# Four FFNs of a two-block model: high and low parts of some matmul operands interleaved in pairs, element by element

## The chip, the cores and the metric

The kernel runs on one core of a Trainium2 chip. The metric is the device time of one execution in microseconds (us), from the kernel's start to its end; every profile below is of one execution of the whole program.

## The reference

Two blocks of a model run one after the other on 512 tokens of width 1024, in float32. What matters here is the first block, which holds four feed-forward layers (FFNs) of width 2816:

```python
def swiglu(x, w_gate, w_up, w_down):
    return (jax.nn.silu(x @ w_gate) * (x @ w_up)) @ w_down

for l in range(DEPTH):                       # DEPTH = 2
    h = rmsnorm(x, ffn1_norm[l])
    x = x + 0.5 * swiglu(h, ffn1_w_gate[l], ffn1_w_up[l], ffn1_w_down[l])
    ...                                      # a mixer: pooling, Fourier, attention
    h = rmsnorm(x, ffn2_norm[l])
    x = x + 0.5 * swiglu(h, ffn2_w_gate[l], ffn2_w_up[l], ffn2_w_down[l])
return rmsnorm(x, final_norm)
```

The second block (an attention mixer, a mixture of experts, a recurrent mixer, a second mixture of experts) is not touched.

## The kernel before

The program calls its stages in the order of the reference: `ffn1_0`, `mixer_0`, `ffn2_0`, `ffn1_1`, `mixer_1`, `ffn2_1`, then `nsa`, `moe_0`, `hgrn` and `moe_1`. Stages do not overlap. "First FFN" below is `ffn1_0`, "second" is `ffn2_0`, "third" is `ffn1_1`, "fourth" is `ffn2_1`.

To keep float32 accuracy with matmuls of the type fp32r (four bytes an element), each operand is split in two: a high part, which is the value as fp32r rounds it, and a low part, which is the value less its high part. A product is then three matmuls into one PSUM bank: high by high, high by low, low by high (`split_matmul`, L117 to L119). The first argument after the output is the stationary operand, which a weight load puts into TensorE before each matmul; the last one is the moving operand, which streams through it, 512 columns at a time.

In an FFN the hidden width is cut into 22 tiles of 128 (`NFT`). For tile n, `gate_up(n, slot)` does 2 x 8 x 3 = 48 matmuls: the weights of tile n are stationary, the normed rows (`norm.high`, `norm.low`, `h_high` and `h_low` in the profile) are moving. The weights have two slots: those of even tiles lie in `w0` (a buffer that lives through the whole program, `w` in the profile), those of odd tiles in `gate_up_high` and `gate_up_low`. After each two tiles `down(c, ...)` does 8 x 2 x 3 = 48 matmuls with the hidden activations stationary and the down weights (`down_high`, `down_low`, four slots) moving. So TensorE's order is gate_up, gate_up, down, 48 matmuls each, 11 times.

ScalarE makes the high parts with a copy (rows L199, gate and up weights L469, down weights L484, hidden activations L486), VectorE the low parts with a subtraction that reads the raw value and the high part (rows L205, weights L530 and L550, hidden activations L553). VectorE also multiplies silu(gate) by up (L543) and adds the result of `down` to x (L567). The raw weights come from HBM through SP's queue into two buffers each.

Two other places of the program are mentioned later. In `hgrn`, ScalarE (L2119, L2120) and VectorE (L2265) work on a tile `m = slot(u)...rearrange("p (n a i) -> p a n i", a=2, i=size)` with `size` going through 1, 2, 4 to 64 for each head: `m[:, 0]` takes `size` neighbouring elements and skips the next `size`. In `nsa`, L1444 has as its moving operand `cT[:, a, :, 2 * j:2 * j + 16 * (NCMP - 1) + 1:16]`, float32 elements that lie 16 elements apart; in the mixer, L1002 is a matmul of the same kind (64 output partitions, the two halves in turn) with a contiguous moving operand.

Of the kernel before, what the change touches and what calls it, by code (L numbers as in the profile page):

```python
# [8 lines left out]
F32R = mybir.dt.float32r  # L9
# [4 lines left out]
SEQ, DM, DFF, EPS = 512, 1024, 2816, 1e-6  # L14
P = 128
TT = SEQ // P
KT = DM // P
# [97 lines left out]
def split_matmul(pe, out, lhsT, rhs, first, last):  # L115

    pe.matmul(out, lhsT[0], rhs[0], start=first, stop=False)  # L117
    pe.matmul(out, lhsT[0], rhs[1], start=False, stop=False)  # L118
    return pe.matmul(out, lhsT[1], rhs[0], start=False, stop=last)  # L119
# [174 lines left out]
def sum_modulation(pe, chip, ada_acc, bank, summed):  # L294

    for j in range(3 * KT):
        for part in range(2):
            rows, at = slice(64 * part, 64 * part + 64), j * P + 64 * part
            last = pe.matmul(bank[rows, j:j + 1], ada_acc[:, at:at + 64], chip.ones[:, 0:1], start=True, stop=True)
    last.then_inc(summed, 1)  # L300
# [14 lines left out]
NCHUNK = NFT // 2  # L315


def ffn(chip, name, which, gain, next_chunk, before=None, final=False):

# [6 lines left out]
    with Scope(nc, name) as s:  # L328
        s.sb("held_for_ada_acc", [P, 3 * DM])
        ada_acc = chip.ada_acc  # L330
        gate_up_ps = [s.ps(f"gate_up{i}", [P, SEQ]) for i in range(4)]
        down_ps = [s.ps(f"down{i}", [P, SEQ]) for i in range(4)]
        norm = SplitNorm(chip, s, down_ps)

        hid_high = [s.sb(f"hid_high{i}", [P, SEQ], F32R) for i in range(4)]
        hid_low = [s.sb(f"hid_low{i}", [P, SEQ], F32R) for i in range(4)]
        norm.allocate(s)
        raw_gu = [s.sb(f"raw_gate_up{i}", [P, 2, KT, P]) for i in range(2)]
        raw_d = [s.sb(f"raw_down{i}", [P, DM]) for i in range(2)]

        gu_high, gu_low = [[w0.rearrange("p (m k n) -> p m k n", m=2, k=KT), s.sb(what, [P, 2, KT, P], F32R)]
                           for w0, what in ((chip.w0_high, "gate_up_high"), (chip.w0_low, "gate_up_low"))]
        d_high = [s.sb(f"down_high{i}", [P, DM], F32R) for i in range(4)]
        d_low = [s.sb(f"down_low{i}", [P, DM], F32R) for i in range(4)]
        silu_gate = [s.sb(f"silu_gate{i}", [P, SEQ]) for i in range(2)]
        product = [s.sb(f"product{i}", [P, SEQ]) for i in range(2)]
        gu_loaded = [s.sem(f"gate_up_loaded{i}") for i in range(2)]
# [19 lines left out]
        @block.sync  # L367
        def _(sp):
            def load(n, slot, again, reused=True):
                if again and reused:  # L370
                    sp.wait_ge(gu_ready, n - 2)
                if again or slot == 1:
                    sp.dma_start(raw_gu[slot][:, :, :, :], gate_up_dram[base + n]).then_inc(gu_loaded[slot], 16)
                if again:
                    sp.wait_ge(d_ready, n - 1)
                sp.dma_start(raw_d[slot][:, :], down_dram[base + n]).then_inc(d_loaded[slot], 16)

            def load_ada(k, slot, again):
                if again:
                    sp.wait_ge(ada_added, k - 1)  # L380
                sp.dma_start(ada_w[slot][:, :], ada_dram[which * KT + k]).then_inc(ada_loaded[slot], 16)

            load(0, 0, False)
            load(1, 1, False)
            load_ada(0, 0, False)
            load_ada(1, 1, False)
            load(2, 0, True, False)
            load(3, 1, True)
            with sp.Fori(1, KT // 2) as i:
                load(4 * i, 0, True)  # L390
                load(4 * i + 1, 1, True)
                load_ada(2 * i, 0, True)
                load(4 * i + 2, 0, True)
                load(4 * i + 3, 1, True)
                load_ada(2 * i + 1, 1, True)
            with sp.Fori(2 * KT, NFT - 1, 2) as n:
                load(n, 0, True)
                load(n + 1, 1, True)
            sp.wait_ge(gu_ready, NFT - 2)
            sp.dma_start(raw_gu[0][:, :, :, :].rearrange("p m k n -> p (m k n)"), next_chunk).then_inc(gu_loaded[0], 16)  # L400
            if final:
                sp.wait_ge(d_ready, NFT - 1)
                sp.dma_start(final_row, chip.dram["final_row"]).then_inc(final_loaded, 16)

        @block.tensor
        def _(pe):
            if before is not None:
                sum_modulation(pe, chip, ada_acc, gate_up_ps[3], before_summed)
            norm.turn_first(pe)
            if before is not None:  # L410
                pe.wait_ge(before_ready, 1)

            def gate_up(n, slot, again=True):
                first = not again and slot == 0
                if not first:
                    pe.wait_ge(gu_ready, n)
                if again:
                    pe.wait_ge(product_ready, n - 1)
                for m in range(2):
                    for k in range(KT):  # L420
                        if first and m == 0:
                            norm.row(pe, k)
                        last = split_matmul(pe, gate_up_ps[2 * slot + m][:, :],
                                            (gu_high[slot][:, m, k, :], gu_low[slot][:, m, k, :]),
                                            (norm.high[:, k, :], norm.low[:, k, :]), k == 0, k == KT - 1)
                        if first and m == 0:
                            norm.turn_next(pe, k)
                last.then_inc(gate_up_done, 1)

            def down(c, slots, again=True):  # L430
                pe.wait_ge(d_ready, 2 * (c + 1))
                pe.wait_ge(hid_ready, 2 * (c + 1))
                for o in range(8):
                    if again or o >= 4:
                        pe.wait_ge(x_added, 8 * c + o - 3)
                    t, half = o // 2, o % 2
                    tokens, cols = slice(t * P, (t + 1) * P), slice(half * 512, (half + 1) * 512)
                    for i, f in enumerate(slots):
                        last = split_matmul(pe, down_ps[o % 4][:, :], (hid_high[f][:, tokens], hid_low[f][:, tokens]),
                                            (d_high[f][:, cols], d_low[f][:, cols]), i == 0, i == 1)  # L440
                    last.then_inc(down_done, 1)

            gate_up(0, 0, False)
            gate_up(1, 1, False)
            gate_up(2, 0)
            gate_up(3, 1)
            down(0, (0, 1), False)
            gate_up(4, 0)
            gate_up(5, 1)
            down(1, (2, 3))  # L450
            with pe.Fori(1, NCHUNK // 2) as i:
                gate_up(4 * i + 2, 0)
                gate_up(4 * i + 3, 1)
                down(2 * i, (0, 1))
                gate_up(4 * i + 4, 0)
                gate_up(4 * i + 5, 1)
                down(2 * i + 1, (2, 3))
            down(NCHUNK - 1, (0, 1))
            if final:
                pe.wait_ge(ada_added, KT)  # L460
                sum_modulation(pe, chip, ada_acc, gate_up_ps[0], ada_summed)
# [2711 lines left out]
def program(nc, dram, out):  # L3173
    with ExitStack() as ctx:
        chip = Chip(nc, ctx, dram)

        def ffn_chunk(which):
            return dram["ffn_gate_up"][which * NFT].rearrange("p m k n -> p (m k n)")

        start(chip, ffn_chunk(0))  # L3180
        for l in range(2):
            ffn(chip, f"ffn1_{l}", l, chip.gain("ffn1_norm", l), dram["mix_w"][l, 0, :, 0:2048], before=2 if l == 1 else None)
            mixer(chip, f"mixer_{l}", l, 0.8 - 0.6 * math.exp(-0.3 * l), ffn_chunk(2 + l), before=l)
            ffn(chip, f"ffn2_{l}", 2 + l, chip.gain("ffn2_norm", l), ffn_chunk(1) if l == 0 else dram["nsa_w"][4, :, 0:2048],
                final=l == 1)
        nsa(chip)
        moe(chip, "moe_0", 0, dram["hgrn_w"][4, :, 0:2048])
        hgrn(chip)
        moe(chip, "moe_1", 1, out=out)
# [152 lines left out]
```

## Time and profile before

| | us |
|---|---|
| median of 3 runs (lowest, highest) | 3271.49 (3269.2, 3275.09) |
| the profiled execution's own time | 3274.21 |
| its span, first to last instruction | 3272.3 |
| TensorE matmuls busy | 3160.9 (97%) |
| VectorE busy | 2027.1 (62%) |
| ScalarE busy | 1435.3 (44%) |

In the profile, PE is TensorE's matmuls, PEld its weight loads, DVE VectorE, ACT ScalarE. A matmul's listed duration runs from its start to a modelled end and overlaps the next one; the distance from start to start tells what it takes in a stream. `a<-b,c` means that tile a is written from b and c; for a matmul b is the moving and c the stationary operand.

### The profile page before, as it was taken

The page shows a single profiled execution, that of the slowest core. Times are in us where ns is not written, and L with a number is a line of the kernel's source. Part 1 is how long each engine was busy: PE and PEld are TensorE (multiplying, and loading weights), DVE is VectorE, ACT ScalarE, POOL GpSimd, SP SyncE. Part 2 cuts the span into 40 slices and gives each one's busy share as a digit, 9 for nine tenths or more (in the row PEclk, how much of TensorE's full clock was granted, in tenths as well). Part 3 has the DMA queues.
Part 4 walks back from the last instruction along what each step waited for, and adds up shares of the span by engine and source line. Part 5 has one row for each costly group of instructions (what it writes and reads, how often), then busy time and mean ns, then how long its engine had stood idle before and what let it go on. Part 6 is the DMA issues. An engine that isn't in the chain of part 4 may idle for free. (4 is left out here: it accounts for less than half of the span.)

```text
span 3272.3 us, 43486 instructions
## 1 busy us (share of the span) xinstructions
PE 3160.9 (97%) x17052; PEld 2524.4 (77%) x17052; DVE 2027.1 (62%) x2706; ACT 1435.3 (44%) x1938; POOL 331.3 (10%) x266
## 2 busy tenths in 40 slices
PE   7999999999999999999999999899999989999998
PEld 6888886788888888867788878556688867777887
DVE  4554527455555554436555554564899957868997
ACT  4222326322233222325322232373588747646885
POOL 0000000000000000000000000252142500002324
PEclk9999999999999999999999999899999999999999
DMA  4332321343323332333433223300899941119998
GB/s 181 149 150 100 120 91 54 134 156 135 115 90 142 154 135 96 121 141 23 174 142 147 106 92 130 84 1 27 334 413 413 350 119 65 67 50 399 415 412 303
DMA packets 100003, 534.00 MB, mean 163 GB/s; under 512 B 22000, under 2 KB 23024, under 8 KB 51456
## 3 DMA queue, kind: packets, MB, share of 16 engines
q1 hardware_dynamic: 89472, 494.01, 40.1%
q0 software_dynamic: 6624, 24.12, 2.6%
q10 hardware_dynamic: 3744, 13.63, 1.0%
q8 instruction: 110, 1.80, 0.2%
q14 instruction: 53, 0.43, 0.0%
HBM read 510.66 MB, written 31.02 MB: 166 GB/s over the span
## 5 line engine op out<-in xcount | busy, mean ns | idle before, releaser
L479 ACT ACTIVATE ffn_silu_gate<-ffn_gate_up 128x512 f32<-128x512 f32 x88 | 52.6, 598 | 941.5 <-PE ffn_gate_up L119 941.5
L543 DVE TENSOR_TENSOR ffn_product<-ffn_silu_gate,ffn_gate_up 128x512 f32<-128x512 f32 x88 | 60.5, 688 | 546.8 <-ACT ffn_silu_gate L479 546.8
L2958 DVE TENSOR_TENSOR moe_low<-moe_raw,moe_high 128x2048 fp32r<-128x2048 f32 x144 | 344.7, 2413 | 19.5 <-ACT moe_high L2826 18.8
L2826 ACT ACTIVATE moe_high<-moe_raw 128x2048 fp32r<-128x2048 f32 x144 | 274.2, 1917 | 12.4 <-PE moe_bank L119 10.3
L117 PE MATMUL ffn_gate_up<-ffn_h_high,w 128*128 128x512 f32 x704 | 276.6, 393 | 0.0
L117 PE MATMUL ffn_down<-ffn_down_high,ffn_hid_high 128*128 128x512 f32 x704 | 274.1, 389 | 0.7 <-DVE x_tok L567 0.7
L118 PE MATMUL ffn_gate_up<-ffn_h_low,w 128*128 128x512 f32 x704 | 274.5, 390 | 0.0
L119 PE MATMUL ffn_gate_up<-ffn_h_high,w 128*128 128x512 f32 x704 | 274.4, 390 | 0.0
L118 PE MATMUL ffn_down<-ffn_down_low,ffn_hid_high 128*128 128x512 f32 x704 | 273.9, 389 | 0.0
L119 PE MATMUL ffn_down<-ffn_down_high,ffn_hid_low 128*128 128x512 f32 x704 | 273.9, 389 | 0.0
L117 PE MATMUL ffn_gate_up<-ffn_h_high,ffn_gate_up_high 128*128 128x512 f32 x704 | 273.9, 389 | 0.0
L118 PE MATMUL ffn_gate_up<-ffn_h_low,ffn_gate_up_high 128*128 128x512 f32 x704 | 273.9, 389 | 0.0
L119 PE MATMUL ffn_gate_up<-ffn_h_high,ffn_gate_up_low 128*128 128x512 f32 x704 | 273.9, 389 | 0.0
L567 DVE SCALAR_TENSOR_TENSOR x_tok<-ffn_down,x_tok 128x512 f32<-128x512 f32 x352 | 231.5, 686 | 65.5 <-PE ffn_down L119 62.1
L1399 POOL MEMSET nsa_k_tok<- 128x1984 f32 x1 | 1.8, 1752 | 2080.0 <-PE nsa_bank L1486 2080.0
L117 PE MATMUL moe_bank<-moe_high,moe_xT_high 128*128 128x512 f32 x384 | 154.4, 402 | 0.0
L117 PEld LDWEIGHTS ffn_down<-ffn_down_high,ffn_hid_high 128*128 128x128 f32 x704 | 132.2, 188 | 28.8 <-DVE x_tok L567 1.5
L119 PEld LDWEIGHTS ffn_gate_up<-ffn_h_high,w 128*128 128x128 f32 x704 | 132.5, 188 | 27.7
L118 PEld LDWEIGHTS ffn_gate_up<-ffn_h_low,ffn_gate_up_high 128*128 128x128 f32 x704 | 132.2, 188 | 27.5
L118 PEld LDWEIGHTS ffn_down<-ffn_down_low,ffn_hid_high 128*128 128x128 f32 x704 | 132.2, 188 | 27.5
L118 PEld LDWEIGHTS ffn_gate_up<-ffn_h_low,w 128*128 128x128 f32 x704 | 132.7, 188 | 26.8
L119 PEld LDWEIGHTS ffn_down<-ffn_down_high,ffn_hid_low 128*128 128x128 f32 x704 | 132.2, 188 | 27.4
(645 smaller groups left out, 7256.2 us busy)
## 6 DMA issues: line engine op xcount, KB each, us to landing
moe_raw<-in_moe_w SPq DMA_DIRECT2D x192, 1024.0 KB, 8.5
ffn_raw_gate_up<-in_ffn_gate_up SPq DMA_DIRECT2D x85, 1024.0 KB, 5.6
ffn_ada_w<-in_ada_w SPq DMA_DIRECT2D x32, 1536.0 KB, 6.7
ffn_raw_down<-in_ffn_down SPq DMA_DIRECT2D x88, 512.0 KB, 3.5
mixer_w_raw<-in_mix_w SPq DMA_DIRECT2D x22, 1024.0 KB, 5.0
hgrn_w_raw<-in_hgrn_w SPq DMA_DIRECT2D x19, 1024.0 KB, 5.0
nsa_w_raw<-in_nsa_w SPq DMA_DIRECT2D x13, 1024.0 KB, 5.0
moe_y<-moe_y ACTq DMA_DIRECT2D x26, 512.0 KB, 7.9
```

Source lines behind the costliest of these rows:

```text
L117: pe.matmul(out, lhsT[0], rhs[0], start=first, stop=False)
L118: pe.matmul(out, lhsT[0], rhs[1], start=False, stop=False)
L119: return pe.matmul(out, lhsT[1], rhs[0], start=False, stop=last)
L479: act.activation(silu_gate[slot][:, :], gate_up_ps[2 * slot][:, :], ACT.Silu).then_inc(silu_done, 1)
L543: dve.tensor_tensor(product[slot][:, :], silu_gate[slot][:, :], gate_up_ps[2 * slot + 1][:, :], ALU.mult)\
L567: dve.scalar_tensor_tensor(out=xs, in0=down_ps[o % 4][:, :], scalar=0.5, in1=xs, op0=ALU.mult, op1=ALU.add).then_inc(x_added, 1)
L1399: pool.memset(cmp_bias, MASKED).then_inc(bias_filled, 1)
L2826: act.activation(high[n % SPLITS][:, :, :], raw[n % RAWS][:, :, :], ACT.Copy).then_inc(high_ready, 1)
L2958: dve.tensor_tensor(low[n % SPLITS][:, :, :], raw[n % RAWS][:, :, :], high[n % SPLITS][:, :, :].bitcast(FP32), ALU.subtract)\
```

## The change

`ffn` gets an argument `paired`. A helper `pair_of` allocates one tile with a last axis of two, and gives two views of it: element 0 of each pair and element 1. Where it is used, the high parts are the elements 0 and the low parts the elements 1, so that neighbouring elements of either part lie 8 bytes apart instead of 4. Sizes, instructions, their order and their waits stay as they are.

- first FFN, `paired="rows"`: `norm.high` and `norm.low` (moving operands of all its gate and up matmuls)
- second FFN, `paired="gate_up"`: `gate_up_high` and `gate_up_low` (stationary operands of the gate and up matmuls of odd tiles)
- third FFN: nothing
- fourth FFN, `paired="down"`: `down_high` and `down_low` in all four slots (moving operands of all its down matmuls)

A fourth value, `"halves"`, is in the code, but no call uses it.

```diff
-def ffn(chip, name, which, gain, next_chunk, before=None, final=False):
+def ffn(chip, name, which, gain, next_chunk, before=None, final=False, paired=None):
...
-        norm.allocate(s)
+        def pair_of(what, shape):
+            pair = s.sb(what, shape + [2], F32R)
+            at = [slice(None)] * len(shape)
+            return pair[tuple(at + [0])], pair[tuple(at + [1])]
+
+        if paired == "rows":
+            norm.allocate(s, *pair_of("h_pair", [P, KT, SEQ]))
+        else:
+            norm.allocate(s)
...
-        gu_high, gu_low = [[w0.rearrange("p (m k n) -> p m k n", m=2, k=KT), s.sb(what, [P, 2, KT, P], F32R)]
-                           for w0, what in ((chip.w0_high, "gate_up_high"), (chip.w0_low, "gate_up_low"))]
-        d_high = [s.sb(f"down_high{i}", [P, DM], F32R) for i in range(4)]
-        d_low = [s.sb(f"down_low{i}", [P, DM], F32R) for i in range(4)]
+        if paired == "gate_up":
+            gu_1 = pair_of("gate_up_pair", [P, 2, KT, P])
+        else:
+            gu_1 = [s.sb(what, [P, 2, KT, P], F32R) for what in ("gate_up_high", "gate_up_low")]
+        gu_high, gu_low = [[w0.rearrange("p (m k n) -> p m k n", m=2, k=KT), w1]
+                           for w0, w1 in zip((chip.w0_high, chip.w0_low), gu_1)]
+        if paired == "down":
+            d_high, d_low = zip(*[pair_of(f"down_pair{i}", [P, DM]) for i in range(4)])
+        else:
+            d_high = [s.sb(f"down_high{i}", [P, DM], F32R) for i in range(4)]
+            d_low = [s.sb(f"down_low{i}", [P, DM], F32R) for i in range(4)]
...
-            ffn(chip, f"ffn1_{l}", l, chip.gain("ffn1_norm", l), dram["mix_w"][l, 0, :, 0:2048], before=2 if l == 1 else None)
+            ffn(chip, f"ffn1_{l}", l, chip.gain("ffn1_norm", l), dram["mix_w"][l, 0, :, 0:2048], before=2 if l == 1 else None,
+                paired="rows" if l == 0 else None)
...
-                final=l == 1)
+                final=l == 1, paired="gate_up" if l == 0 else "down")
```

## Rows read from the trace of the kernel before

**Rows 1.** The page's head and its part 1: busy us (share) xinstructions.

```profile
span 3272.3 us, 43486 instructions
...
PE   3160.9 (97%) x17052; PEld 2524.4 (77%) x17052; DVE 2027.1 (62%) x2706; ACT 1435.3 (44%) x1938; POOL 331.3 (10%) x266
```

**Rows 2.** Busy time by stretch: the first, the second and the fourth FFN.

```profile
core 0: us, PE busy (x) PEld busy (x) DVE busy (x) ACT busy (x) POOL busy (x), PEclk, DMA share, GB/s
22.00:388.00 366.00, 364.12 (x1654) 301.30 (x1653) 190.54 (x194) 101.76 (x108) 0.00 (x0) 1.00 0.32 125
607.00:969.00 362.00, 361.73 (x1603) 299.44 (x1602) 188.81 (x191) 101.19 (x106) 0.00 (x0) 1.00 0.33 126
1562.00:1928.00 366.00, 364.97 (x1697) 302.11 (x1695) 191.96 (x200) 103.55 (x113) 0.00 (x0) 1.00 0.33 125
```

**Rows 3.** TensorE's waits, 0 to 400 us: total, times, longest.

```profile
PE ffn_down L117 <- DVE x_tok L567: 0.2, 1, 0.2
```

**Rows 4.** Timeline in the first FFN: start, duration, engine, line.

```profile
99.78 0.39 PE L117 MATMUL ffn_gate_up<-ffn_h_high,ffn_gate_up_high 128*128 128x512 f32 x1
...
100.23 0.39 PE L119 MATMUL ffn_gate_up<-ffn_h_high,ffn_gate_up_low 128*128 128x512 f32 x1
100.24 0.19 PEld L117 LDWEIGHTS ffn_gate_up<-ffn_h_high,ffn_gate_up_high 128*128 128x128 f32 x1
100.46 0.39 PE L117 MATMUL ffn_gate_up<-ffn_h_high,ffn_gate_up_high 128*128 128x512 f32 x1
...
111.34 0.39 PE L117 MATMUL ffn_down<-ffn_down_high,ffn_hid_high 128*128 128x512 f32 x1
```

**Rows 5.** Groups of TensorE by shape, first FFN (22 to 388 us), four of nine.

```profile
L117 PE MATMUL ffn_gate_up<-ffn_h_high,w 128*128 128x512 f32 x176 | 69.2, 393 | 0.0
L118 PE MATMUL ffn_gate_up<-ffn_h_low,w 128*128 128x512 f32 x176 | 68.7, 390 | 0.0
...
L117 PE MATMUL ffn_down<-ffn_down_high,ffn_hid_high 128*128 128x512 f32 x176 | 68.6, 390 | 0.2 <-DVE x_tok L567 0.2
L118 PE MATMUL ffn_down<-ffn_down_low,ffn_hid_high 128*128 128x512 f32 x176 | 68.5, 389 | 0.0
```

**Rows 6.** Timelines of plain float32 matmuls: contiguous (L1024, L1002), 16 elements apart (L1444).

```profile
486.96 13.47 PE L1024 MATMUL mixer_bank<-mixer_w_raw,mixer_af 128*128 128x512 f32 x31
...
481.89 1.09 PE L1002 MATMUL mixer_bank<-mixer_w_raw,mixer_af 128*64 128x128 f32 x16
...
1994.63 7.25 PE L1444 MATMUL nsa_bank<-nsa_cT,nsa_qT 128*64 128x124 f32 x64
```

**Rows 7.** Timeline of `hgrn`'s first head: size 1, then size 64.

```profile
2695.30 0.69 DVE L2265 TENSOR_TENSOR hgrn_decayed<-hgrn_decayed,hgrn_kq 128x512 f32<-128x512 f32 x1 [0.23 <-ACT hgrn_decayed L2120]
...
2705.42 0.69 DVE L2265 TENSOR_TENSOR hgrn_decayed<-hgrn_decayed,hgrn_kq 128x512 f32<-128x512 f32 x1
...
2694.51 0.45 ACT L2119 ACTIVATE hgrn_decayed<-hgrn_decayed 128x256 f32<-128x256 f32 x1 [1.72 <-DVE hgrn_decayed L2258]
...
2703.08 0.40 ACT L2119 ACTIVATE hgrn_decayed<-hgrn_decayed 128x256 f32<-128x256 f32 x1
```

**Rows 8.** Weight loads of 64 and of 128 columns: durations min/median/max in ns.

```profile
L1002 PEld LDWEIGHTS mixer_bank<-mixer_w_raw,mixer_af x64: 133/137/138, 481.9 to 1438.6; 128*64 128x64 f32 x64
...
L118 PEld LDWEIGHTS ffn_gate_up<-ffn_h_low,ffn_gate_up_high x704: 187/188/188, 36.0 to 1901.9; 128*128 128x128 f32 x176
```

**Rows 9.** The splitting instructions: durations min/median/max in ns, all four FFNs.

```profile
L469 ACT ACTIVATE ffn_gate_up_high<-ffn_raw_gate_up x44: 1905/1917/1923, 28.6 to 1871.5; 128x2048 fp32r<-128x2048 f32 x44
...
L530 DVE TENSOR_TENSOR ffn_gate_up_low<-ffn_raw_gate_up,ffn_gate_up_high x44: 2281/2283/2294, 30.6 to 1873.5; 128x2048 fp32r<-128x2048 f32 x44
...
L484 ACT ACTIVATE ffn_down_high<-ffn_raw_down x88: 1038/1047/1053, 38.5 to 1903.3; 128x1024 fp32r<-128x1024 f32 x88
...
L550 DVE TENSOR_TENSOR ffn_down_low<-ffn_raw_down,ffn_down_high x88: 1210/1218/1227, 40.9 to 1908.9; 128x1024 fp32r<-128x1024 f32 x88
...
L205 DVE SCALAR_TENSOR_TENSOR ffn_h_low<-ffn_down,cols,ffn_h_high x32: 750/751/752, 20.8 to 1568.2; 128x512 fp32r<-128x512 f32 x32
```

More of the change, by code:

```diff
@@ L422, in gate_up @@
                             norm.row(pe, k)
-                        last = split_matmul(pe, gate_up_ps[2 * slot + m][:, :],
-                                            (gu_high[slot][:, m, k, :], gu_low[slot][:, m, k, :]),
-                                            (norm.high[:, k, :], norm.low[:, k, :]), k == 0, k == KT - 1)
+                        bank, rows = gate_up_ps[2 * slot + m][:, :], (norm.high[:, k, :], norm.low[:, k, :])
+                        if paired == "halves":
+                            bank, *rows = [ap.rearrange("p (a t) -> p t a", a=2) for ap in (bank, *rows)]
+                        last = split_matmul(pe, bank, (gu_high[slot][:, m, k, :], gu_low[slot][:, m, k, :]),
+                                            rows, k == 0, k == KT - 1)
                         if first and m == 0:
```

## The prediction

> **What bounds the kernel now.** I read the page's head first: TensorE's matmuls are busy 97% of a span of 3272.3 us [rows 1]. A matmul's listed time overlaps the next one, so a share of 97% alone does not prove that TensorE sets the pace. The second view is therefore the busy time by stretch for the three FFNs that the change touches: TensorE is busy 364.1 of 366, 361.7 of 362 and 365.0 of 366 us, VectorE a little over half, ScalarE under 30% [rows 2]. The third is TensorE's waits: in the first 400 us, behind the very first wait, it waited once for VectorE, for 0.2 us [rows 3]. So in an FFN nothing feeds TensorE too late, and the stage lasts as long as its matmuls take in a row.
>
> What one takes is read from the timeline, start to start. From 99.78 to 111.34 us there are 51 matmuls: 11.56 / 51 = 226.7 ns each, in gate and up and in down alike [rows 4]. A weight load begins when the matmul before begins (100.24 against 100.23), lasts 0.19 us and lies wholly under it; the matmul that uses it starts at 100.46.
>
> **The change, part by part.** No instruction, wait or DMA is added, removed or moved. What changes is the distance between neighbouring elements, 8 bytes instead of 4, in three kinds of access: moving reads, stationary reads, and the reads and writes of the engines that split.
>
> *How many.* The groups of an FFN have 176 matmuls each [rows 5]; six of them are gate and up, three are down. Rows in the first FFN: 6 x 176 = 1056 moving reads become strided. Down weights in the fourth: 3 x 176 = 528. Odd gate and up weights in the second: three groups, 528 weight loads.
>
> *A moving read.* The trace has no fp32r matmul with elements 8 bytes apart. It has two plain float32 kinds of one form that differ in this: L1002 reads contiguously, 15 starts in 1.09 - 0.27 = 0.82 us, 55 ns for 128 columns or 0.43 ns a column; L1444 reads elements 64 bytes apart, 63 starts in 7.25 - 0.40 = 6.85 us, 108.7 ns for 124 columns or 0.877 ns [rows 6] (0.27 and 0.40 being one matmul's own listed time). Both send their results to the two halves of the partitions in turn, and the halves run side by side: L1024, on all partitions, takes (13.47 - 0.59) / 30 = 429 ns for 512 columns, 0.84 ns a column, twice L1002's. So in one half a column takes 0.85 ns when contiguous and 1.75 ns when far apart. Elements far apart thus double the time of a read.
>
> Now the number that decides for me: the fp32r stream takes 226.7 / 512 = 0.443 ns a column, so four neighbouring elements take 1.77 ns. That is the 1.75 ns which L1444 pays for a single far element. I read both as one price: about 1.76 ns for each fetch of a group of four neighbouring elements, whether four or one of them are used. This is an inference, not a row. It gives for elements 8 bytes apart, two useful ones to a group, 0.885 ns a column and 453 ns a matmul, 226.7 more than now. Plain float32 would not notice that (it takes 0.84 ns a column anyway), fp32r, which goes at 0.443, would.
>
> The bounds: below, nothing, if the second element of a group keeps the stream going; a little above, 429 ns (+202), if a strided fp32r column costs what a plain float32 one costs; above, every strided element pays L1444's 1.75 ns, 512 x 1.75 = 896 ns (+669). A gain is excluded: nothing is read in fewer steps. I take +226.7, since it follows from the two rows that agree.
>
> The Trainium skill speaks against this. Its page "SBUF — State Buffer" (the box on SBUF cachelines, under the port swizzle) says that SBUF has 16-byte lines and that two accesses to a line suffice for full bandwidth; elements 8 bytes apart make exactly two. By it the three edits cost nothing and the time stays 3271.5 us. L1444's 64 bytes agree with the rule, and so do the 8-byte rows of `hgrn`; no row here shows a matmul that streams at 0.443 ns a column under it.
>
> *A stationary read.* A load of 64 columns takes 137 ns, one of 128 takes 188 [rows 8]: 51 ns for 64 columns, 0.8 ns a column, 102 ns of streaming and some 86 fixed. At 1.76 ns for two useful elements, 128 columns need 113 ns, 11 more. The load begins with the matmul before and the next matmul starts 226.7 ns later, so 39 ns are free: cost nothing. Bound above: streaming doubles, the load takes 290 ns, and the 34 ns between its end and the matmul [rows 4] stay: 324 - 226.7 = 97 ns, times 528 = 51 us; if the 34 ns can be used up, 63 ns and 33 us. I take nothing, because 0.8 ns a column is slow enough for two elements per fetch.
>
> *The splits.* Reads and writes 8 bytes apart are in the trace: in `hgrn` at size 1, VectorE takes 0.69 us as at size 64, with both inputs and the output strided; ScalarE 0.45 against 0.40 for 256 elements [rows 7]. So VectorE pays nothing, ScalarE up to 0.2 ns an element: a gate-and-up copy 1.92 to 2.3 us, a down copy 1.05 to 1.25 [rows 9]. I cost this at nothing. What hides it: a weight slot is free for two blocks of 48 matmuls, 2 x 48 x 226.7 ns = 21.8 us, before TensorE needs it again, and its copy and subtraction take 1.92 + 2.28 us. Bound above, doubled: 11 subtractions of 2.28 us in the second FFN or 22 of 1.22 us in the fourth, 25 or 27 us on a VectorE that is idle for over 170 of 366 us. Without cover, that is what they would cost. Only the first FFN's opening has VectorE and TensorE taking turns (8 subtractions of 0.75 us); doubled it is at most 6 us, and slower matmuls there hide more of it.
>
> *The sum.* 1056 x 226.7 = 239.4 us in the first FFN, nothing in the second, 528 x 226.7 = 119.7 us in the fourth: 359.1 us. The span becomes 3272.3 + 359.1 = 3631.4, and with the 1.9 us that the profiled execution has around its span 3633.3. That execution was 2.7 us above the median of the runs, so I predict 3630 us. With 202 ns a matmul it is 3272 + 320 = 3592; with the dearest weight load 3630 + 51 = 3681.
>
> **The rivals.**
>
> *Strided moving reads are free.* The two elements of a group follow so fast that 0.443 ns a column holds. For it: `hgrn`'s rows show no cost at 8 bytes on VectorE and little on ScalarE. Against it: those engines take over 0.8 ns an element, half the pace in question, and ScalarE, the faster of the two, already shows a little. It decides wherever a group can be fetched in 0.89 ns instead of 1.76. Not slower than before: 3271.5 us. It is also the way in which the change would do nothing. The rule cited above from the Trainium skill ("SBUF — State Buffer", SBUF cachelines) is this rival.
>
> *Only the weight loads cost.* Moving reads are free and the load outgrows its 226.7 ns: 3272 + 33 to 51 = 3305 to 3323 us. Against it: the load's own pace is the slower one.
>
> *Every strided element pays a fetch of its own.* 1584 x 669 ns = 1060 us, 4331 us. Against it: VectorE at 8 bytes would show it, and does not.
>
> *Part of the price.* A read-ahead that runs under the weight load or the gap between matmuls could hide some of it: anything from 3325 to 3590 us. No row speaks for it.
>
> **How the numbers follow.** Half pace, with or without the dear weight load, 3592 to 3681 us: 0.77. Free: 0.15. Part of the price: 0.04. Weight loads alone: 0.02. Every element: 0.02. The range must hold 0.8: the first case and most of "part", 3400 to 3690 us; the likeliest case's own range is 3592 to 3681. What differs by under 0.2% (6.5 us) can't be told from no change here. Slower holds all but the free case, and 0.01 of that: 0.85; same 0.14; faster 0.01, for a free change that lands on the lucky side.
>
> **What the profile after would show.** If I am right, the first FFN lasts some 600 us in place of 366: its gate and up matmuls start 453 ns apart and its down matmuls 227; the fourth FFN lasts some 485 us, with down 453 apart; the second and third are as they were; weight loads of the odd tiles in the second take under 227 ns; VectorE's splits keep their durations. If the moving reads are free, all starts stay 227 ns apart. If the weight loads cost, the odd tiles of the second FFN alone stretch. What would make the prediction wrong is the inference of one price per group of four: it rests on 1.77 and 1.75 ns being the same thing.

## The result and the profile after

| | before | after |
|---|---|---|
| median of 4 runs, us (lowest, highest) | 3273.18 (3269.2, 3275.09) | 3635.27 (3629.85, 3650.19) |
| ratio after / before, 95% interval | | 1.1107 (1.1086, 1.1128) |
| profiled execution, us; its span | its span: [rows 1] | 3629.85; 3627.9 |
| first FFN, first to last matmul start, us | 362.25 | 599.85 |
| second and third FFN (they follow each other), same | 730.09 | 735.56 |
| fourth FFN, same | 362.44 | 480.95 |

The three lower rows are read from the timelines: the first start of a 512-column matmul of the stage against its last (21.60 and 621.45 us for the first FFN after). They grew by 237.6, 5.5 and 118.5 us, 361.6 together; the medians differ by 362.1. The kernel before has one run more here than in the table ahead of the prediction.

Part 1 of the page, after:

```profile
PE 3519.9 (97%) x17052; PEld 2558.8 (71%) x17052; DVE 2030.1 (56%) x2706; ACT 1436.9 (40%) x1938; POOL 330.9 (9%) x266
```

Against [rows 1] each engine has as many instructions as before. TensorE's busy time grew by 359 us, VectorE's by 3 and ScalarE's by 1.6.

Busy time by stretch, the first to the fourth FFN after, columns as in [rows 2]:

```profile
22.00:628.00 606.00, 604.33 (x1704) 324.11 (x1704) 192.79 (x201) 102.13 (x111) 0.00 (x0) 1.00 0.20 77
840.00:1210.00 370.00, 368.83 (x1616) 305.06 (x1616) 192.45 (x198) 105.76 (x111) 0.00 (x0) 1.00 0.33 128
1210.00:1560.00 350.00, 348.83 (x1625) 290.14 (x1626) 180.39 (x187) 97.92 (x105) 0.00 (x0) 0.99 0.35 135
1800.00:2290.00 490.00, 487.72 (x1682) 315.52 (x1684) 201.25 (x213) 108.90 (x119) 0.00 (x0) 0.99 0.25 98
```

TensorE is still busy from end to end of each FFN, at a granted clock of 0.99 to 1.00, its upper level (2.4 GHz); VectorE and ScalarE do what they did in more time. So the time is in the matmuls, not in a wait or the clock.

Timelines: the first and the last of 48 matmuls in a row, for gate and up of the first FFN, of an odd tile of the second, and down of the fourth:

```profile
142.81 0.64 PE L117 MATMUL ffn_gate_up<-ffn_h_pair,ffn_gate_up_high 128*128 128x512 f32 x1
...
164.12 0.63 PE L119 MATMUL ffn_gate_up<-ffn_h_pair,ffn_gate_up_low 128*128 128x512 f32 x1
...
879.36 0.40 PE L117 MATMUL ffn_gate_up<-ffn_h_high,ffn_gate_up_pair 128*128 128x512 f32 x1
...
890.33 0.40 PE L119 MATMUL ffn_gate_up<-ffn_h_high,ffn_gate_up_pair 128*128 128x512 f32 x1
...
2026.21 0.62 PE L117 MATMUL ffn_down<-ffn_down_pair,ffn_hid_high 128*128 128x512 f32 x1
...
2047.50 0.63 PE L119 MATMUL ffn_down<-ffn_down_pair,ffn_hid_low 128*128 128x512 f32 x1
```

From start to start: 21.31 / 47 = 453.4 ns with the rows in pairs and 21.29 / 47 = 453.0 with the down weights in pairs, where [rows 4] had 226.7 (most of the tiles are at 453, some at 451). With only the stationary weights in pairs it is 10.97 / 47 = 233.4 ns. All other tiles stay at 226.6 to 227.5, but for the first tile of each FFN, which waits for its rows before the change too, and one down block of the second FFN (233.3).

Durations (min/median/max, ns) of the load and the splits that touch the paired weights of the second FFN:

```profile
L117 PEld LDWEIGHTS ffn_gate_up<-ffn_h_high,ffn_gate_up_pair x176: 192/193/194, 857.1 to 1186.6; 128*128 128x128 f32 x176
...
L486 ACT ACTIVATE ffn_gate_up_pair<-ffn_raw_gate_up x11: 2042/2062/2071, 849.9 to 1155.6; 128x2048 fp32r<-128x2048 f32 x11
L547 DVE TENSOR_TENSOR ffn_gate_up_pair<-ffn_raw_gate_up,ffn_gate_up_pair x11: 2284/2284/2293, 851.9 to 1158.1; 128x2048 fp32r<-128x2048 f32 x11
```

A load takes 193 ns in place of 188 [rows 8]. VectorE's subtractions have their old durations [rows 9]; ScalarE's copy rose from 1917 to 2062 ns, 0.07 ns an element (the down weights' copy in the fourth FFN from 1047 to 1130, 0.08). In the first FFN TensorE waited for VectorE once, for 17.9 us at the very start; before the change that wait was 18.5 us.

### The profile page after: what moved, and what is told of

Its sections match the earlier page's. It is cut to its first block and busy times, and to the rows that moved or that the text cites. A ratio compares the mean times of both kernels' runs of the same rounds, so it can differ in the third digit from the quotient of the medians.

```text
span 3627.9 us, 43486 instructions
## 1 busy us (share of the span) xinstructions
PE 3519.9 (97%) x17052; PEld 2558.8 (71%) x17052; DVE 2030.1 (56%) x2706; ACT 1436.9 (40%) x1938; POOL 330.9 (9%) x266
## 5 line engine op out<-in xcount | busy, mean ns | idle before, releaser
L117 PE MATMUL ffn_gate_up<-ffn_h_high,w 128*128 128x512 f32 x528 | 208.2, 394 | 0.0
L118 PE MATMUL ffn_gate_up<-ffn_h_low,w 128*128 128x512 f32 x528 | 206.2, 390 | 0.0
L119 PE MATMUL ffn_gate_up<-ffn_h_high,w 128*128 128x512 f32 x528 | 206.2, 390 | 0.0
L119 PE MATMUL ffn_down<-ffn_down_high,ffn_hid_low 128*128 128x512 f32 x528 | 205.6, 389 | 0.0
L118 PE MATMUL ffn_down<-ffn_down_low,ffn_hid_high 128*128 128x512 f32 x528 | 205.6, 389 | 0.0
L119 PE MATMUL moe_bank<-moe_high,moe_xT_low 128*128 128x512 f32 x384 | 150.3, 391 | 0.0
L118 PE MATMUL moe_bank<-moe_low,moe_xT_high 128*128 128x512 f32 x384 | 149.8, 390 | 0.0
L118 PE MATMUL ffn_gate_up<-ffn_h_low,ffn_gate_up_high 128*128 128x512 f32 x352 | 137.0, 389 | 0.0
L117 PE MATMUL ffn_gate_up<-ffn_h_high,ffn_gate_up_high 128*128 128x512 f32 x352 | 137.0, 389 | 0.0
L119 PE MATMUL ffn_gate_up<-ffn_h_high,ffn_gate_up_low 128*128 128x512 f32 x352 | 137.0, 389 | 0.0
L547 DVE TENSOR_TENSOR w<-ffn_raw_gate_up,w 128x2048 fp32r<-128x2048 f32 x44 | 100.8, 2291 | 48.8 <-ACT w L486 48.8
```

The lines of the kernel that those rows point to most:

```text
L547: dve.tensor_tensor(gu_low[slot][:, :, :, :], raw_gu[slot][:, :, :, :], gu_high[slot][:, :, :, :].bitcast(FP32), ALU.subtract).then_inc(gu ...
```

## The experiments

Each kernel is the changed one with the calls and layouts named (the ninth is the kernel before). "Rows" are the moving operands of gate and up, "pace" is the distance from start to start over 48 matmuls. Below, "off by two" and the like count elements of 4 bytes.

**1. Other distances, all FFNs.** The first FFN's rows get one element in every four (16 bytes), the third's alternate in runs of four high and four low, the fourth's in runs of two, and the second's odd weights (stationary) are 16 bytes apart.

```diff
+    elif how == "every4":
+        T = s.sb("h_laid", [P, KT // 2, SEQ, 4], F32R)
+        parts = [[T[:, k // 2, :, 2 * (k % 2) + c] for k in range(KT)] for c in range(2)]
...
+    elif how in ("twos", "fours", "fours_off"):
+        n, off = (2, 0) if how == "twos" else (4, 2 if how == "fours_off" else 0)
+        T = s.sb("h_laid", [P, KT * SEQ * 2 + 4], F32R)
+        U = T[:, off:off + KT * SEQ * 2].rearrange("p (k a c b) -> p k a c b", k=KT, c=2, b=n)
+        parts = [[U[:, k, :, c, :] for k in range(KT)] for c in range(2)]
...
+        elif paired == "gate_up_every4":
+            gu_1 = s.sb("gate_up_laid", [P, KT, P, 4], F32R)[:, :, :, :].rearrange("p k n (c m) -> p c m k n", c=2)
```

> Rows of the first FFN 16 bytes apart (every fourth element), rows of the third in fours (four high, four low), rows of the fourth in twos (two high, two low), odd gate and up weights of the second 16 bytes apart. Theory (a fetch brings an aligned group of four elements and takes 1.76 ns, so a matmul costs the groups that it touches): gate and up matmuls start 512 x 1.76 = 901 ns apart in the first FFN, 227 in the third, 451 in the fourth; the second FFN's odd weight loads stream 128 x 1.76 = 225 ns instead of 102, last some 311 ns, and their matmuls start about 345 ns apart. In all 3272 + 712 + 62 + 0 + 237 = 4283 us. Rival A (any step that is not to the neighbour costs a second cycle, whatever its size): 451 in the first, 283 in the third, 339 in the fourth, odd tiles of the second 233; about 3690 us. Rival B (two neighbours suffice for full pace, wherever they lie): 451 or more in the first, 227 in the third and in the fourth.

Measured: 3797.65 us (one run; the kernel before 3274.31). Timelines, first and last of 48: one in four, stationary one in four (with one load inside), runs of four, runs of two:

```profile
90.27 0.66 PE L156 MATMUL ffn_gate_up<-ffn_h_laid,ffn_gate_up_high 128*128 128x512 f32 x1
...
111.95 0.66 PE L158 MATMUL ffn_gate_up<-ffn_h_laid,ffn_gate_up_low 128*128 128x512 f32 x1
...
965.67 0.40 PE L156 MATMUL ffn_gate_up<-ffn_h_high,ffn_gate_up_laid 128*128 128x512 f32 x1
...
966.14 0.31 PEld L156 LDWEIGHTS ffn_gate_up<-ffn_h_high,ffn_gate_up_laid 128*128 128x128 f32 x1
...
966.38 0.40 PE L156 MATMUL ffn_gate_up<-ffn_h_high,ffn_gate_up_laid 128*128 128x512 f32 x1
...
976.72 0.39 PE L158 MATMUL ffn_gate_up<-ffn_h_high,ffn_gate_up_laid 128*128 128x512 f32 x1
...
1576.06 0.39 PE L156 MATMUL ffn_gate_up<-ffn_h_laid,w 128*128 128x512 f32 x1
...
1586.97 0.39 PE L158 MATMUL ffn_gate_up<-ffn_h_laid,w 128*128 128x512 f32 x1
...
2185.54 0.63 PE L156 MATMUL ffn_gate_up<-ffn_h_laid,ffn_gate_up_high 128*128 128x512 f32 x1
...
2206.84 0.63 PE L158 MATMUL ffn_gate_up<-ffn_h_laid,ffn_gate_up_low 128*128 128x512 f32 x1
```

In this order 461.3, 235.1, 232.1 and 453.2 ns. My reason falls here: by one price per fetched group the lone elements had to cost 901 ns, and they cost hardly more than pairs. Both rivals fall too: A had 283 ns for runs of four and 339 for runs of two, B had 227 for runs of two. The loads, on the other hand, behave by that price (309 ns, expected 311), and yet the matmuls are 235 ns apart, where 345 were expected: a matmul starts (966.38) before its own load, listed from 966.14 for 0.31 us, is over. The Trainium skill says that a matmul can begin before its weight load is complete ("TensorE: Matmul & The Clock Gate", "Architectural detail: the array is 16× 32×32, not 1× 128×128"); these rows agree.

The second FFN still grew by some 25 us, from 361.1 to 385.8 between its first and last matmul start. Only 528 x 8.4 ns = 4.4 us of that is the pace. Most of the rest is a wait that the kernel before does not have; TensorE's waits, 854 to 1242 us:

```profile
PE ffn_down L156 <- DVE x_tok L631: 14.4, 9, 5.4
```

ScalarE's copies and VectorE's subtractions into a tile with elements 16 bytes apart take 3866 and 3876 ns in place of 1917 and 2283 [rows 9], and VectorE's additions to x, which stand behind them in its order, came too late for `down`. So the splits are hidden at 8 bytes, but not at 16.

**2. Farther apart, and runs of four off a boundary.** Rows one in sixteen (64 bytes) in the first FFN, runs of four shifted by two elements in the second, one in three in the third; the fourth's odd weights in pairs. The one-in-sixteen layout:

```diff
+    elif how == "every16":
+        T = s.sb("h_laid", [P, SEQ, 16], F32R)
+        parts = [[T[:, :, 2 * k + c] for k in range(KT)] for c in range(2)]
```

> Rows of the first FFN 64 bytes apart, rows of the second in fours that begin two elements behind a multiple of four, rows of the third 12 bytes apart (every third element), odd gate and up weights of the fourth in pairs. Theory (groups of four, 1.76 ns each): gate and up matmuls start 901 ns apart in the first FFN as with 16 bytes, 451 in the second since each four lies in two groups, 676 in the third since four elements touch three groups, and 233 in the odd tiles of the fourth: 3272 + 712 + 237 + 474 + 4 = 4699 us. Rival A (any step costs a second cycle): 451 in the first and in the third, 283 in the second, about 3820 us. Rival B (two neighbours suffice): 227 in the second.

Measured: 3972.22 us (one run). First and last of 48, in the same order of FFNs:

```profile
138.99 0.61 PE L156 MATMUL ffn_gate_up<-ffn_h_laid,ffn_gate_up_high 128*128 128x512 f32 x1
...
159.36 0.61 PE L158 MATMUL ffn_gate_up<-ffn_h_laid,ffn_gate_up_low 128*128 128x512 f32 x1
...
1001.20 0.63 PE L156 MATMUL ffn_gate_up<-ffn_h_laid,ffn_gate_up_high 128*128 128x512 f32 x1
...
1022.46 0.63 PE L158 MATMUL ffn_gate_up<-ffn_h_laid,ffn_gate_up_low 128*128 128x512 f32 x1
...
1615.71 0.63 PE L156 MATMUL ffn_gate_up<-ffn_h_laid,ffn_gate_up_high 128*128 128x512 f32 x1
...
1636.88 0.63 PE L158 MATMUL ffn_gate_up<-ffn_h_laid,ffn_gate_up_low 128*128 128x512 f32 x1
```

433.4, 452.3 and 450.4 ns, where the theory had 901, 451 and 676 (4699 us in all) and rival A 283 for the shifted fours. Distance hardly matters from 8 bytes on: 8, 12, 16 and 64 bytes all cost 0.85 to 0.90 ns a column. What matters is whether four neighbours fill a group that starts on a 16-byte boundary: runs of four do on it (232 ns) and don't two elements off it (452).

**3. The same data read as plain float32.** The FFN's gate and up matmuls get their operands with the bits relabelled float32 (first FFN contiguous, second in pairs, third one in four; the fourth is as before the change), so one instruction does more work.

```diff
+                        if which in F32_ROWS:
+                            w, rows = [[ap.bitcast(FP32) for ap in aps] for aps in (w, rows)]
```

> The gate and up matmuls of the first three FFNs read the same bits as plain float32: contiguous rows in the first FFN, rows in pairs in the second, rows 16 bytes apart in the third; the fourth is as before. Theory (groups of four, 1.76 ns each, and plain float32 takes 0.84 ns a column by itself): 429 ns in the first, the larger of 429 and 451 in the second, 901 in the third, so that pairs cost plain float32 at most 22 ns a matmul where they cost fp32r 224: 3272 + 214 + 237 + 712 = 4435 us. Rival A (a step doubles whatever the pace is): 429, 858 and 858 ns, about 4800 us. If a float32 matmul reads its operand twice, 16 bytes apart would give 1800 ns in the third.

Measured: 6317.21 us (one run). First and last of 48 instructions, pairs and then one in four; and TensorE's line of the page:

```profile
1503.82 1.06 PE L156 MATMUL ffn_gate_up<-ffn_h_laid,ffn_gate_up_high 128*128 128x512 f32 x2
...
1546.12 1.06 PE L158 MATMUL ffn_gate_up<-ffn_h_laid,ffn_gate_up_low 128*128 128x512 f32 x2
...
2618.10 1.98 PE L156 MATMUL ffn_gate_up<-ffn_h_laid,ffn_gate_up_high 128*128 128x512 f32 x2
...
2702.70 1.98 PE L158 MATMUL ffn_gate_up<-ffn_h_laid,ffn_gate_up_low 128*128 128x512 f32 x2
...
PE 6199.1 (98%) x20220; PEld 3168.2 (50%) x20220; DVE 2029.5 (32%) x2706; ACT 1435.3 (23%) x1938; POOL 331.7 (5%) x266
```

Each float32 matmul shows as two records (20220 in place of 17052: 3 x 1056 more), which I read as two passes and had not counted; hence the total, far above the 4435 us expected. Per pass the expected numbers came out: contiguous 429 ns (47 instructions in 40.34 us), pairs 42.30 / 94 = 450, one in four 84.60 / 94 = 900. Rival A (858 ns for pairs) falls. So the price of about 1.76 ns a group holds for a float32 pass, and what L1444 showed in [rows 6] belongs to that type; in fp32r a lone element costs half of it.

**4. Odd weights in pairs in all four FFNs, nothing else.**

```diff
-                paired="rows" if l == 0 else None)
+                paired=('gate_up', 'gate_up')[l])
...
-                final=l == 1, paired="gate_up" if l == 0 else "down")
+                final=l == 1, paired=('gate_up', 'gate_up')[l])
```

> Only the odd gate and up weights are in pairs, in all four FFNs; rows and down weights are as before. Theory now, from the trace after the change (loads 5 ns longer, matmuls of odd tiles 233.3 ns apart instead of 226.7): 4 x 528 x 6.6 ns = 14 us, 3286 us, ratio 1.0043. Rival, as the prediction had it (the load has 39 ns to spare): no difference, ratio 1.000.

Measured: 3287.43 us, ratio 1.004 (1.0026, 1.0054), 13.1 us more. 48 matmuls of an odd tile in the first FFN:

```profile
90.75 0.39 PE L156 MATMUL ffn_gate_up<-ffn_h_high,ffn_gate_up_pair 128*128 128x512 f32 x1
...
101.72 0.40 PE L158 MATMUL ffn_gate_up<-ffn_h_high,ffn_gate_up_pair 128*128 128x512 f32 x1
```

233.4 ns again, in all four FFNs, with loads of 193 ns. The small price of paired stationary weights is real: 2112 x 6.7 ns = 14 us. The high and the low parts cost it alike: split by line, the distances from one start to the next are 233.3 to 233.4 ns on all three lines.

**5. Where contiguous runs start.** Rows only: contiguous off by two in the first FFN, off by one in the second; runs of eight on a boundary in the third, off by two in the fourth.

```diff
+    elif how in ("off1", "off2"):
+        off = int(how[3:])
+        T = s.sb("h_laid", [P, 2 * KT * SEQ + 4], F32R)
+        U = T[:, off:off + 2 * KT * SEQ].rearrange("p (c k a) -> p c k a", c=2, k=KT)
...
```

> All weights as before the change; only the rows (moving operands of gate and up) are laid out anew, one way in each FFN: in the first FFN contiguous but starting 8 bytes behind a 16-byte boundary; in the second contiguous, starting 4 bytes behind one; in the third alternating runs of eight high and eight low parts, each run starting on a boundary; in the fourth the same runs starting 8 bytes behind one. Theory (a full aligned group of four goes at 1.77 ns, what is not part of one goes element by element at about 0.885 ns, decided inside the access group by group): first and second 227 to 229 ns from start to start, third 227 to 233, fourth (one full group and four single elements in every eight, 5.31 ns) 340 ns. Span 3272 + 1056 x 0.113 + at most 10 = 3391 to 3402 us. Rival (decided for the whole access: where it starts off a boundary all of it goes at half pace): first and second 451, third 227 to 233, fourth 451; span 3272 + 3 x 1056 x 0.225 = 3985 us. Third possibility (the run's length alone decides, not where it starts): all four 227 to 233, span 3275 to 3300 us; it would leave the half pace of the shifted runs of four unexplained.

Measured: 3427.21 us (one run). Off by two, off by one, runs of eight off by two (an even and an odd tile):

```profile
114.79 0.40 PE L161 MATMUL ffn_gate_up<-ffn_h_laid,w 128*128 128x512 f32 x1
...
125.77 0.40 PE L163 MATMUL ffn_gate_up<-ffn_h_laid,w 128*128 128x512 f32 x1
...
710.68 0.39 PE L161 MATMUL ffn_gate_up<-ffn_h_laid,w 128*128 128x512 f32 x1
...
721.84 0.40 PE L163 MATMUL ffn_gate_up<-ffn_h_laid,w 128*128 128x512 f32 x1
...
1719.52 0.49 PE L161 MATMUL ffn_gate_up<-ffn_h_laid,w 128*128 128x512 f32 x1
...
1734.97 0.52 PE L163 MATMUL ffn_gate_up<-ffn_h_laid,w 128*128 128x512 f32 x1
...
1822.51 0.51 PE L161 MATMUL ffn_gate_up<-ffn_h_laid,ffn_gate_up_high 128*128 128x512 f32 x1
...
1838.79 0.50 PE L163 MATMUL ffn_gate_up<-ffn_h_laid,ffn_gate_up_low 128*128 128x512 f32 x1
```

233.6, 237.4, 328.7 and 346.4 ns; runs of eight on a boundary 233 to 235. The rival (452 ns wherever an access starts off a boundary) falls, and so does "length alone": the pace is decided group by group inside the access. The total is some 25 us above what was expected, since everything cost 6 to 11 ns more than 227, even down with contiguous weights (233.4 ns). The widened row tile had pushed the tiles behind it by 32 bytes; so it had in the FFNs of experiments 1, 2 and 7 whose rows alternate in runs of two or four. That became experiment 8.

**6. The changed kernel without the rows.**

```diff
-                paired="rows" if l == 0 else None)
+                paired=None)
```

> The changed kernel with the rows of the first FFN contiguous again; the odd gate and up weights of the second FFN and the down weights of the fourth stay in pairs. If each edit's cost stands by itself: 3273.2 + 528 x 0.2244 (down) + 528 x 0.0066 (weights) = 3395 us, so the rows alone are worth 240 us of 362. Rival (the costs share something, so that the rest does not shrink to its own sum): anything over 3400 or under 3388 us.

Measured: 3392.83 us, ratio 1.0365 (1.035, 1.038). Busy time of the first FFN and of the fourth:

```profile
20.00:384.00 364.00, 363.43 (x1610) 300.93 (x1608) 190.04 (x192) 102.62 (x109) 0.00 (x0) 1.00 0.33 127
...
1564.00:2047.00 483.00, 483.00 (x1630) 311.31 (x1629) 195.46 (x199) 104.91 (x111) 0.00 (x0) 1.00 0.25 96
```

From first to last matmul start the first FFN is back at 361.3 us, the fourth keeps 480.5. The parts add up: 3635.27 - 3392.83 = 242 us for the rows (240 expected), 119 for the rest.

**7. Interleaved, but in runs of four.** Rows of the first FFN and down weights of the fourth alternate four high, four low; the weights of the second are contiguous.

```diff
+def fours_of(s, what):
+
+    U = s.sb(what, [P, 2 * DM], F32R)[:, :].rearrange("p (a c b) -> p a c b", c=2, b=4)
+    return Fours(U[:, :, 0, :]), Fours(U[:, :, 1, :])
```

> High and low parts still stored in one tile, but alternating in runs of four elements (16 bytes) that start on a 16-byte boundary, for the rows of the first FFN and the down weights of the fourth; the odd weights of the second FFN are not interleaved. If a full aligned group keeps nearly the contiguous pace, as in the third FFN of the first experiment (232 to 233 ns): 1584 x 6 ns = 9.5 us over the kernel before, 3283 us. Rival (the run's cost depends on the group's other half being read next, so down, whose high and low parts take turns in another order, pays more): down at 451 ns, 3273 + 6 + 118 = 3397 us.

Measured: 3282.37 us, ratio 1.0033 (1.002, 1.0045). Down of the fourth FFN:

```profile
1717.59 0.39 PE L177 MATMUL ffn_down<-ffn_down_laid,ffn_hid_high 128*128 128x512 f32 x1
...
1728.51 0.39 PE L179 MATMUL ffn_down<-ffn_down_laid,ffn_hid_low 128*128 128x512 f32 x1
```

232.3 ns in place of 453. Of the 356 us (237.6 + 118.5) that interleaving rows and down weights cost, 8 are left when the unit is four elements. Some of these belong to the slid tiles: down of the first FFN, with contiguous weights, takes 233.3 ns here. In down of the fourth FFN the high parts still start at the same address modulo 512 bytes as the hidden activations, and their matmuls take 231 to 232 ns, so some 5 ns seem to be the runs' own price. Nothing beats the contiguous layout: no run here was faster than before.

**8. Only the starts moved.** All parts contiguous; a part starts some bytes later in its tile.

```diff
+        def moved(what, shape, by):
+            n = math.prod(shape[1:])
+            flat = s.sb(what, [P, n + 16], F32R)[:, by:by + n]
...
```

> No pairs anywhere; every part is contiguous, as before the change. Only where one set of tiles starts is moved: in the first FFN the rows 32 bytes behind a 64-byte boundary, in the second the odd gate and up weights 32 bytes behind one, in the third the down weights 32 bytes behind one, in the fourth the rows 16 bytes behind one; everything else keeps to its 64-byte boundaries. In the runs with interleaved rows, tiles laid out behind the widened row tile had slid by 32 bytes, and down matmuls with contiguous weights there took 233.3 ns in place of 226.7. Theory (a contiguous operand that does not start on a 64-byte boundary costs 16 cycles of 2.4 GHz, 6.7 ns, a matmul, moving or stationary): 233.3 ns in gate and up of the first and fourth FFN, in the odd tiles of the second and in down of the third, 226.7 elsewhere; 3168 x 6.7 ns = 21 us, 3295 us. Variant (moving operands alone): the odd tiles of the second stay at 226.7, 18 us, 3291 us. Rival (the slide of 32 bytes had nothing to do with it): 226.7 everywhere, 3274 us.

Measured: 3296.3 us, ratio 1.0069 (1.005, 1.0088). The total came near the 3295 expected, but not all of the places did: down of the first, second and fourth FFN was to keep 226.7 ns. Down of the first FFN, whose operands both start on 64-byte boundaries:

```profile
102.55 0.39 PE L117 MATMUL ffn_down<-ffn_down_high,ffn_hid_high 128*128 128x512 f32 x1
...
113.47 0.41 PE L119 MATMUL ffn_down<-ffn_down_high,ffn_hid_low 128*128 128x512 f32 x1
```

232.3 ns. The padding had moved these tiles by 128 bytes. By the allocation, all operands before start at 64 modulo 512 bytes; wherever moving and stationary now differ, the pace is 232 to 235 ns, and where they don't (gate and up of the third FFN, even tiles of the second) it is 226.6 to 227.5. So the theory of the boundary does not suffice, and the distance between the two operands' starts takes its place.

**9. Everything moved together, in the kernel before.**

```diff
+        ctx.enter_context(nc.sbuf_tensor("ahead", [P, 8], FP32))
         self.x = ctx.enter_context(nc.sbuf_tensor("x_tok", [P, TT, DM], FP32))
```

> The kernel before the change, with one unused tile of 32 bytes allocated ahead of everything, so that every tile in the on-chip memory, the even weights too, starts 32 bytes later; nothing else differs. In the run of the starts, matmuls took 232 to 235 ns also where both operands started on 64-byte boundaries (down of the first, second and fourth FFN), but 128 bytes apart when both addresses are taken modulo 512 bytes; in the kernel before all operands have the same address modulo 512. Theory (the distance between the two operands' starts, modulo some power of two, costs the 5 to 8 ns; the start itself does not): all four FFNs keep 226.7 ns, the time is that of before, 3274 us within 6. Rival (the start counts: not on a 64-byte boundary): 232 to 235 ns in every FFN, 4 x 1584 x 6 ns = 38 us, 3312 us.

Measured: 3272.97 us, ratio 0.9998 (0.9988, 1.0007). An odd tile of the second FFN:

```profile
673.74 0.39 PE L118 MATMUL ffn_gate_up<-ffn_h_high,ffn_gate_up_high 128*128 128x512 f32 x1
...
684.39 0.39 PE L120 MATMUL ffn_gate_up<-ffn_h_high,ffn_gate_up_low 128*128 128x512 f32 x1
```

226.6 ns; the median tile of every kind takes 226.7 in every FFN. The start itself costs nothing.

**10. Four distances.** As 8, with padding of 512 bytes, rows alone; the diff is against 8.

```diff
-                paired=("rows", 8) if l == 0 else ("down", 8))
+                paired=("rows", 64) if l == 0 else ("rows", 32))
...
-                final=l == 1, paired=("gate_up", 8) if l == 0 else ("rows", 4))
+                final=l == 1, paired=("rows", 16) if l == 0 else ("rows", 112))
```

> Contiguous parts, all tiles as before modulo 512 bytes, only the rows slid against the weights: by 256 bytes in the first FFN, by 64 in the second, by 128 in the third, by 448 in the fourth. Theory (distance between the operands' starts): gate and up take 232 to 235 ns in the second, third and fourth FFN, in the first too if the distance counts modulo 512 and 226.7 if it counts modulo 256; down 226.7 everywhere, since its operands keep their places modulo 512. Three or four FFNs x 1056 x 6 ns = 19 to 25 us: 3293 to 3299 us. Rival (only the start against a 64-byte boundary counts): 226.7 everywhere, 3274 us.

Measured: 3285.3 us (one run). Rows 256 bytes away from the weights, 64 and 128:

```profile
112.12 0.39 PE L117 MATMUL ffn_gate_up<-ffn_h_high,w 128*128 128x512 f32 x1
...
122.77 0.39 PE L119 MATMUL ffn_gate_up<-ffn_h_high,w 128*128 128x512 f32 x1
...
711.57 0.40 PE L117 MATMUL ffn_gate_up<-ffn_h_high,ffn_gate_up_high 128*128 128x512 f32 x1
...
722.33 0.39 PE L119 MATMUL ffn_gate_up<-ffn_h_high,ffn_gate_up_low 128*128 128x512 f32 x1
...
1306.70 0.40 PE L117 MATMUL ffn_gate_up<-ffn_h_high,w 128*128 128x512 f32 x1
...
1317.66 0.39 PE L119 MATMUL ffn_gate_up<-ffn_h_high,w 128*128 128x512 f32 x1
```

226.6, 228.9 and 233.2 ns, and 233.4 at 448 bytes. A distance of 256 bytes costs nothing, which fits a distance that counts modulo 256; 64 costs a third of what 128 does, but 448, which is 64 short of 512, as much as 128. The total is some 8 us under the 3293 expected for three FFNs; 4 of them are the second FFN's, which pays 2.3 ns a matmul and not 6.

## Why the prediction was right, and where its reason was not

*What bounds an FFN.* Right: TensorE's row of matmuls. Each nanosecond on a matmul came out in the time, and in the changed kernel no engine became late.

*The moving read.* The number is right: +226.3 to +226.7 in most tiles where +226.7 stood, and over a whole FFN 237.6 us / 1056 = 225 and 118.5 / 528 = 224 ns. The reason is not. The step that failed is "one price ... for each fetch of a group of four neighbouring elements, whether four or one of them are used": in fp32r a full aligned group goes at 1.77 ns, but every element outside one costs 0.85 to 0.90 ns by itself, at 8, 12, 16 and 64 bytes alike (experiments 1 and 2). At 8 bytes both say 0.885 ns a column; that the time came out was luck. At 16 bytes the reason would have been wrong by 440 ns a matmul. That 1.77 (a group in fp32r) and 1.75 (L1444's lone float32 element) agree was no evidence: the second is the price of a lone element in a float32 pass (experiment 3), another rule. The upper bound of 896 ns, taken from it, is not reached in fp32r at any distance tried. "Plain float32 would not notice" holds to 5%: 429 to 450 ns a pass.

*The rule that spoke against it.* "SBUF — State Buffer" of the Trainium skill (SBUF cachelines) lets two hits on a 16-byte line suffice. For these moving reads it does not hold: pairs, runs of two, and runs of four off by two all hit a line twice and take 452 to 453 ns; all four elements are needed. For VectorE's splits at 8 bytes the trace agrees with it (2284 against 2283 ns).

*The stationary read.* The load was forecast at 199 ns and took 193. The step that failed is "39 ns are free: cost nothing": the pace went to 233.4 ns, 528 x 6.7 = 3.5 us in the second FFN. From the listed end of a load to its matmul the trace has 35.6 ns before and 37.5 after, so a longer load found no free time there; the prediction kept these 34 ns in its bound above and spent them in its likeliest case. Cover counted in listed durations misled both ways: a load that fits under its matmul cost 6.7 ns, one that is far too long (309 ns) cost 8.4 (experiment 1).

*The splits.* Right: VectorE unchanged, ScalarE +0.07 to 0.08 ns an element (0.2 allowed), all hidden. At 16 bytes they would not have been (experiment 1).

*The rivals.* Free reads are excluded by the 453 ns, the weight loads alone by experiment 4 (they are worth 3.5 us a FFN, not 33 to 51), part of the price by the full 226. "Every strided element pays a fetch of its own" had the wrong price, 896 ns a matmul against 453, but of the recorded mechanisms it is the nearest to what experiments 1 and 2 show: a lone element pays by itself, at half of that price. It was given 0.02.

*The sum.* 239.4, 0 and 119.7 us were predicted, 237.6, 5.5 and 118.5 came. Of the 5.5 in the second and third FFN, 3.5 are the weight loads; 1.2 are the third FFN's first tile, which no edit touches. The span grew by 355.6 us, 6 less than the FFNs: the other stages took less in that execution. Single executions of one kernel differ by as much (3269 to 3275 us before).

What stays open: why a lone element 64 bytes apart (433 ns) is cheaper than one 16 bytes apart (461). That the weight load's reads and the moving reads meet in the memory would explain both the 6 ns of paired weights and the price of the starts' distance, and it fits that contiguous weights are listed with loads of 208 ns in place of 188 while the moving operand is in pairs (first and fourth FFN after); but nothing here shows it directly.

## What to carry to other kernels

Before interleaving operands for a matmul that is the bound, look at the moving operand: in fp32r, what came in full groups of four neighbours on a 16-byte boundary went at 227 to 237 ns for 512 columns, what never did at 433 to 461, runs of eight that hold one such group each at 329 to 346; the same interleaving in runs of four cost this kernel 0.3% in place of 11. Two rows that give the same price are evidence only if they are of the same type and read in the same way: the cheap test is a third distance, at which the two explanations part. An edit of a layout also slides the tiles behind it, so read the pace of a group that the edit doesn't touch before putting a few nanoseconds down to the edit.

## What was not expected of the hardware

- Contiguous fp32r operands cost 226.6 ns a matmul when moving and stationary start at the same address modulo 512 bytes or 256 bytes apart, 229 at 64 bytes of distance, and 232 to 233.4 at 32 (down in experiment 5), 128 and 448 (experiments 8 and 10), up to 3%; sliding both together changes nothing.
- A matmul with plain float32 operands stands in the trace as two records, 429 ns each for 512 contiguous columns, where fp32r has one of 226.7.
- By the listed times a matmul starts before its own weight load is over: loads of 309 ns stand in a stream at 235 ns (experiment 1).
- ScalarE and VectorE write 2048 elements 8 bytes apart in 2062 and 2284 ns, but 16 bytes apart in 3866 and 3876 (experiment 1): for them the second useful element of a group does matter.
